# Stick-breaking: one head's sums over keys as plain fp32 products, the other head's as products of two rounded parts

## The chip, the core and the metric

The kernel runs on one core of one Trainium2 chip. Its engines run side by side and meet by semaphores: TensorE (PE, with its weight loads listed as PEld), VectorE (DVE), ScalarE (ACT), GpSimd (POOL) and the DMA queues. The metric is the device time of the whole program in microseconds (us), as the median of several runs.

## What is computed

The reference is a transformer block (two attentions and a mixture of experts) and behind it two hybrid layers. Each hybrid layer has a retention half and a stick-breaking half. Only the stick-breaking half is touched:

```python
def stick_breaking(q, k, v):          # 8 heads of 64, 1024 positions
    def block(args):                  # 128 queries at a time
        mask = key_pos[None, :] < t[:, None]
        z = jnp.einsum('bhqd,bhsd->bhqs', qi, k) * scale
        log_beta = jax.nn.log_sigmoid(z)
        log_keep = jnp.where(mask, jax.nn.log_sigmoid(-z), 0.0)
        suffix = lax.cumsum(log_keep, axis=3, reverse=True) - log_keep
        a = jnp.where(mask, jnp.exp(log_beta + suffix), 0.0)
        return jnp.einsum('bhqs,bhse->bhqe', a, v)
```

With softplus(z) = log(1 + exp(z)) the weight is exp(z - sum of softplus over the keys from this one up to the query). The sum over keys is what the change treats.

## The kernel before

`stick_breaking_phase` runs once in each of the two hybrid layers. Keys stand on the partitions, queries along the free axis. The work is cut into 48 units a layer: four pairs of heads; for each pair the upper half of the queries (half 1) and then the lower one (half 0); for each half the tiles of 128 keys from the last to the first. A unit holds both heads of the pair, so its tiles are 128 x 2 x up to 512. In half 1 the eight units are 128, 256, 384, 512, 512, 512, 512, 512 queries wide, in half 0 the four units are 128, 256, 384, 512 wide. Below, "unit 0" to "unit 11" are the units of a pair in this order; a "wide" unit is 512 wide.

What one unit needs, in the program's names:

- `score` (TensorE, L3011 and for tiles on the diagonal L3017): z = k.q in three products of rounded parts (fp32r: fp32 with a shortened mantissa), the two heads on the two halves of the rows.
- `copy_z` (ScalarE, L3087), `cap` (VectorE, L3151, min with 40), `exp` (ScalarE, L3093), `log` (ScalarE, L3099) and `soften` (VectorE, L3156, max with z): the softplus, in `soft`.
- The softplus is split in two fp32r parts: `hi`, head 0 by VectorE (in `soften`, L3160) and head 1 by ScalarE (`high`, L3106), and `lo` = soft - hi for both heads at once by VectorE (`split`, L3165).
- `add_up` (TensorE, L3025 and L3029) adds the triangle product of `hi` and `lo` to the running sum of each head in PSUM (`psT`), four matmuls.
- `weigh` (VectorE, L3172): z minus the sum; `weights` (ScalarE, L3111): exp of it.
- `carry` (TensorE, L3039) then adds what the triangle left out (`past_r`), four more matmuls of the same `hi` and `lo`, so that `psT` is right for the next key tile. The last unit of a half has no carry.
- `multiply` (TensorE, L3052): weights times v, in plain fp32; the two heads go to the two halves of the columns. After the last unit of a half, `gate_o` (VectorE, L3179) takes the product out of PSUM, and the next half's `multiply` waits for that (`o_taken`).

The order on each engine is written out by hand. For unit n: TensorE does add_up(n), multiply(n-1), in some units a `turn` (four transposes of the next pair's q or k, L2997), score(n+4), carry(n). ScalarE does exp(n+2), log(n+2), copy_z(n+3), weights(n), high(n+2), and `take` (L3079) where there was a turn. VectorE does weigh(n), soften(n+2) with its hi, cap(n+3), split(n+2), then `gate_o` or `lower` (L3143, the rest of what `take` took) where they fall due. A turn waits for the `lower` before it. `soft` has 2 buffers, `hi` and `lo` 3 each.

Of the kernel before, what the change touches and what calls it, by code (L numbers as in the profile page):

```python
# [5 lines left out]
F = mybir.dt.float32  # L6
# [7 lines left out]
P = 128  # L14
# [2887 lines left out]
def stick_breaking_phase(nc, k, tag, layer, proj, y, after):  # L2902
# [6 lines left out]
    with ExitStack() as stack:  # L2909
# [3 lines left out]
        ZB, SPLIT_B, LEAD = 4, 3, 2  # L2913
        z = [s_.sb(f"z{p}", [P, 2, CH]) for p in range(ZB)]
        soft, w = ([s_.sb(f"{n}{p}", [P, 2, CH]) for p in range(2)] for n in ("soft", "w"))
        hi, lo = ([s_.sb(f"{n}{p}", [P, 2, CH], R) for p in range(SPLIT_B)] for n in ("hi", "lo"))
# [9 lines left out]
        hi0_done, hi1_done, lo_done, summed, carried, weighed, w_done, product, o_taken = (s_.sem(n) for n in (  # L2926
            "hi0_done", "hi1_done", "lo_done", "summed", "carried", "weighed", "w_done", "product", "o_taken"))
# [37 lines left out]
        def wait_split_free(engine, n):  # L2965
# [23 lines left out]
        def _(pe):  # L2989
# [42 lines left out]

            def carry(n):
# [39 lines left out]
        def _(act):  # L3073
# [15 lines left out]
            def exp(n):  # L3089
                if n < N:  # L3090
                    ap = soft[n % 2][:, :, cols(n)]
# [3 lines left out]
            def log(n):  # L3095
                if n < N:
                    ap = soft[n % 2][:, :, cols(n)]
# [273 lines left out]
```

## Time and profile before

| | |
|---|---|
| median of 3 runs | 3125.47 us (3124.26 to 3129.9) |
| profiled execution, span | 3127.5 us |
| stick-breaking, layer 1, from its first scores to its last product | some 2087 to 2300 us |
| stick-breaking, layer 2 | some 2806 to 3020 us |
| TensorE, whole span | 2781.4 us busy (89%) |
| VectorE, whole span | 1788.2 us busy (57%) |
| ScalarE, whole span | 1243.1 us busy (40%) |

The two stretches are 14% of the span, and the rest of the program is not touched. A busy share is the time in which at least one instruction was under way; back-to-back instructions overlap by some tenths of a microsecond, so a phase's length is read from the start of its first instruction to the start of the next phase. The granted clock of TensorE is given as a share of 2.4 GHz: 1.00 is full, 0.50 is 1.2 GHz.

### The profile page before, as it was taken

The numbers are of one execution on the slowest core, as the hardware profiler recorded it, in microseconds if no ns is written. First come the engines' busy times: TensorE is split into PE (matmuls) and PEld (weight loads), VectorE is DVE, ScalarE is ACT, GpSimd is POOL, SyncE is SP. The second block draws the span as 40 slices with busy tenths as digits, with TensorE's granted clock in tenths as the row PEclk, the third lists the DMA queues.
The fourth block names the chain that finished last, engine by engine and source line by source line (L and its number), as shares of the span: only waits on it lengthen the run. The fifth ranks groups of instructions, "written<-read, shape, count | busy, mean of one in ns | idle before, by whom it ended". The sixth has DMA issues, their size and how long they took to land. (4 is left out here: it accounts for less than half of the span.)

```text
span 3127.5 us, 57146 instructions
## 1 busy us (share of the span) xinstructions
PE 2781.4 (89%) x22094; PEld 2182.9 (70%) x22094; DVE 1788.2 (57%) x3365; ACT 1243.1 (40%) x2263; POOL 311.1 (10%) x463
## 2 busy tenths in 40 slices
PE   8998896888977999999878999878888999978888
PEld 6787664666846877777667888765567888765557
DVE  4762787887251222222255677469865667559874
ACT  4332564776041100001064322258842322248861
POOL 0001563000031222222100000000000000000000
PEclk9999997999988999999989999989989999978989
DMA  5222664211377999999865233351035223260024
GB/s 192 81 74 98 216 176 147 67 48 50 104 286 272 378 374 378 380 374 378 323 225 170 68 105 111 112 174 28 1 125 178 68 88 108 89 203 28 14 80 143
DMA packets 226699, 509.23 MB, mean 163 GB/s; under 512 B 29376, under 2 KB 102016, under 8 KB 201824
## 3 DMA queue, kind: packets, MB, share of 16 engines
q1 hardware_dynamic: 202736, 448.67, 40.1%
q0 software_dynamic: 22640, 58.01, 6.8%
q8 instruction: 107, 1.75, 0.2%
q14 instruction: 64, 0.52, 0.1%
q10 hardware_dynamic: 1152, 0.27, 0.0%
HBM read 414.14 MB, written 93.66 MB: 162 GB/s over the span
## 5 line engine op out<-in xcount | busy, mean ns | idle before, releaser
L1933 PE MATMUL ps<-w_up,ex_xT 128*32 128x384 f32 x3072 | 344.0, 489 | 17.2 <-DMA w_up<-in_w_dram 16.4
L1935 PE MATMUL ps<-w_up,ex_xT 128*32 128x128 f32 x3072 | 348.0, 274 | 0.0
L1935 PEld LDWEIGHTS ps<-w_up,ex_xT 128*32 128x32 f32 x3072 | 330.9, 110 | 0.3
L1884 DVE TENSOR_TENSOR ex_hid<-ps,ex_act 32x128 f32<-32x128 f32 x96 | 28.2, 294 | 302.8 <-PE ps L1935 301.9
L927 ACT CAST next_w<-early 128x512 fp32r<-128x512 f32 x128 | 79.7, 623 | 256.6 <-PE ps L1245 219.4
L1960 PE MATMUL ps<-w_down,ex_hT 128*32 128x512 f32 (+1 forms) x1536 | 173.4, 491 | 7.5 <-DMA w_down<-in_w_dram 4.0
L1962 PE MATMUL ps<-w_down,ex_hT 128*32 128x256 f32 x768 | 173.6, 383 | 0.0
L1029 DVE TENSOR_TENSOR next_w<-early,next_w 128x512 fp32r<-128x512 f32 x128 | 88.3, 690 | 134.7 <-ACT next_w L927 133.8
L694 PE MATMUL ps<-mix_in_wh,mix_in_xh 128*128 128x512 f32 x384 | 152.8, 398 | 7.2 <-DVE mix_in_xl L474 3.7
L696 PE MATMUL ps<-mix_in_wh,mix_in_xl 128*128 128x512 f32 x384 | 151.0, 393 | 0.0
L695 PE MATMUL ps<-mix_in_wl,mix_in_xh 128*128 128x512 f32 x384 | 151.0, 393 | 0.0
L1933 PEld LDWEIGHTS ps<-w_up,ex_xT 128*32 128x32 f32 x3072 | 119.6, 110 | 28.3 <-DMA w_up<-in_w_dram 23.7
L1893 DVE COPY ex_y<-ps 32x256 f32<-32x256 f32 x96 | 41.0, 427 | 171.8 <-PE ps L1962 161.4
L298 POOL DMA_DIRECT2D x<-y x12 | 6.5, 540 | 1276.2 <-PE ps L674 1276.2
L3052 PE MATMUL ps<-stick_w,stick_v 128*64 128x512 f32 (+3 forms) x384 | 91.1, 556 | 38.0 <-DVE gT L3179 36.1
L1243 PE MATMUL ps<-next_w,in_sh 128*128 128x512 f32 x288 | 112.0, 389 | 0.0
L1244 PE MATMUL ps<-next_w,in_sh 128*128 128x512 f32 x288 | 112.0, 389 | 0.0
L1245 PE MATMUL ps<-next_w,in_sl 128*128 128x512 f32 x288 | 112.0, 389 | 0.0
L1846 ACT COPY ex_xT<-ps 128x768 f32<-128x768 f32 x33 | 26.4, 799 | 196.5 <-PE ps L1914 196.5
L3156 DVE TENSOR_TENSOR stick_soft<-stick_z,stick_soft 128x256 f32<-128x256 f32 (+2 forms) x96 | 91.7, 955 | 21.4 <-ACT stick_soft L3099 20.7
L1243 PE MATMUL ps<-next_w,next_x 128*128 128x512 f32 x256 | 102.2, 399 | 0.0
L1244 PE MATMUL ps<-next_w,next_x 128*128 128x512 f32 x256 | 101.3, 396 | 0.0
(510 smaller groups left out, 7449.8 us busy)
## 6 DMA issues: line engine op xcount, KB each, us to landing
w_up<-in_w_dram SPq DMA_DIRECT2D x128, 1024.0 KB, 15.5
w_down<-in_w_dram SPq DMA_DIRECT2D x64, 1024.0 KB, 15.6
proj<-in_st SPq DMA_DIRECT2D x104, 256.0 KB, 2.0
da_w_ada<-in_w_ada_dram SPq DMA_DIRECT2D x32, 768.0 KB, 4.4
in_right<-in_w_in_dram SPq DMA_DIRECT2D x16, 1024.0 KB, 5.3
early<-in_w_in_dram SPq DMA_DIRECT2D x14, 1024.0 KB, 5.5
x<-proj SPq DMA_DIRECT2D x24, 512.0 KB, 5.7
proj<-mix_in_out SPq DMA_DIRECT2D x40, 256.0 KB, 2.0
```

The source lines that it names most:

```text
L694: pe.matmul(o, xh[:, kt, tok], wb[0], start=(kt == 0), stop=False)
L695: pe.matmul(o, xh[:, kt, tok], wb[1], start=False, stop=False)
L696: last = pe.matmul(o, xl[:, kt, tok], wb[0], start=False, stop=(kt == KT - 1))
L1243: pe.matmul(o, h[:, j, cols], wh[:, n % RING, :], start=first, stop=False, skip_group_check=n >= PLAIN)
L1244: pe.matmul(o, h[:, j, cols], wl[:, n % RING, :], start=False, stop=False, skip_group_check=n >= PLAIN)
L1245: return pe.matmul(o, l[:, j, cols], wh[:, n % RING, :], start=False, stop=end, skip_group_check=n >= PLAIN)
L1933: pe.matmul(o[group(g), :], tokens[g], wh[j][:, q, 0:HM], start=first, stop=end)
L1935: last = pe.matmul(o[BR:P, g * HQ:(g + 1) * HQ], tokens[g], wh[j][:, q, HM:], start=first and g == 0, stop=end, skip_group_check=True)
L1960: pe.matmul(psY[group(g), cols], hT[:, q, group(g)], wy[j][:, i, cols], start=first, stop=end)
L1962: last = pe.matmul(psY[BR:P, g * YQ:(g + 1) * YQ], hT[:, q, group(g)], wy[j][:, i, YM:], start=first and g != 1, stop=end, skip_group_chec ...
L3052: end = pe.matmul(psO[a * DS:(a + 1) * DS, cols(n)], v[:, s, ch:ch + DS], w[n % 2][:, a, cols(n)], start=first(n), stop=last(n), skip_grou ...
L3156: dve.tensor_tensor(ap, z[n % ZB][:, :, cols(n)], ap, ALU.max).then_inc(softed, 1)
```

## The change

Head 1 of each pair is no longer split. `add_up` and `carry` multiply the softplus itself by the fp32 triangles (`upto`, `past`, taken from the loaded constants) in one plain fp32 product each, instead of two fp32r products each. Head 0 stays as it was. `high` on ScalarE disappears; `split` on VectorE works on one head; `hi` and `lo` shrink to one head; `soft`, which TensorE now reads until the carry, gets 4 buffers, and `cap` waits for the sums of four units back instead of for `high`.

```diff
-        ZB, SPLIT_B, LEAD = 4, 3, 2
+        ZB, SOFT_B, SPLIT_B, LEAD = 4, 4, 3, 2
@@ add_up(n)
-                for a in range(2):
-                    pe.wait_ge((hi0_done, hi1_done)[a], n + 1)
-                    pe.matmul(psT[:, a, cols(n)], upto_r[:], hi[n % SPLIT_B][:, a, cols(n)], start=first(n), stop=False,
-                              skip_group_check=True)
+                pe.wait_ge(softed, n + 1)
+                pe.matmul(psT[:, 1, cols(n)], upto, soft[n % SOFT_B][:, 1, cols(n)], start=first(n), stop=True, skip_group_check=True)
+                pe.wait_ge(hi_done, n + 1)
+                pe.matmul(psT[:, 0, cols(n)], upto_r[:], hi[n % SPLIT_B][:, cols(n)], start=first(n), stop=False, skip_group_check=True)
                 pe.wait_ge(lo_done, n + 1)
-                for a in range(2):
-                    end = pe.matmul(psT[:, a, cols(n)], upto_r[:], lo[n % SPLIT_B][:, a, cols(n)], start=False, stop=True,
-                                    skip_group_check=True)
-                end.then_inc(summed, 1)
+                pe.matmul(psT[:, 0, cols(n)], upto_r[:], lo[n % SPLIT_B][:, cols(n)], start=False, stop=True,
+                          skip_group_check=True).then_inc(summed, 1)
@@ carry(n)
-                for i, part_ in enumerate((hi, lo)):
-                    for a in range(2):
-                        end = pe.matmul(psT[:, a, cols(n)], past_r[:], part_[n % SPLIT_B][:, a, cols(n)], start=False, stop=(i == 1),
-                                        skip_group_check=True)
-                end.then_inc(carried, 1)
+                for part_ in (hi, lo):
+                    pe.matmul(psT[:, 0, cols(n)], past_r[:], part_[n % SPLIT_B][:, cols(n)], start=False, stop=part_ is lo, skip_group_check=True)
+                pe.matmul(psT[:, 1, cols(n)], past, soft[n % SOFT_B][:, 1, cols(n)], start=False, stop=True,
+                          skip_group_check=True).then_inc(carried, 1)
@@ ScalarE
-            def high(n):
-                if n < N:
-                    act.wait_ge(softed, n + 1)
-                    if n >= SPLIT_B:
-                        wait_split_free(act, n - SPLIT_B)
-                    act.copy(hi[n % SPLIT_B][:, 1, cols(n)], soft[n % 2][:, 1, cols(n)]).then_inc(hi1_done, 1)
@@ VectorE
             def cap(n):
                 if n < N:
                     dve.wait_ge(copied, n + 1)
-                    if n >= 2:
-                        dve.wait_ge(hi1_done, n - 1)
+                    if n >= SOFT_B:
+                        wait_sums_done(dve, n - SOFT_B)
...
             def split(n):
-                dve.wait_ge(hi0_done, n + 1)
-                dve.wait_ge(hi1_done, n + 1)
-                dve.tensor_tensor(lo[n % SPLIT_B][:, :, cols(n)], soft[n % 2][:, :, cols(n)], hi[n % SPLIT_B][:, :, cols(n)].bitcast(F),
+                dve.wait_ge(hi_done, n + 1)
+                dve.tensor_tensor(lo[n % SPLIT_B][:, cols(n)], soft[n % SOFT_B][:, 0, cols(n)], hi[n % SPLIT_B][:, cols(n)].bitcast(F),
                                   ALU.subtract).then_inc(lo_done, 1)
```

## Rows read from the trace of the kernel before

**Rows 1.** Busy time by stretch, both layers (us, engines, PEclk, DMA share, GB/s).

```profile
2087.00:2300.00 213.00, 179.62 (x944) 110.73 (x944) 182.95 (x261) 176.78 (x254) 0.00 (x0) 0.90 0.09 28
2806.00:3020.00 214.00, 184.88 (x944) 113.12 (x944) 183.22 (x262) 177.78 (x257) 0.00 (x0) 0.87 0.09 28
```

**Rows 2.** Groups by line and shape, layer 1: count, busy us, mean ns, idle before.

```profile
L3165 DVE TENSOR_TENSOR stick_lo<-stick_soft,stick_hi 128x1024 fp32r<-128x1024 f32 x24 | 29.4, 1223 | 1.9 <-ACT stick_hi L3106 0.7
...
L3165 DVE TENSOR_TENSOR stick_lo<-stick_soft,stick_hi 128x512 fp32r<-128x512 f32 x8 | 5.5, 692 | 0.6
```

**Rows 3.** Timeline of VectorE, one wide unit of the last pair: start us, us.

```profile
2268.33 1.22 DVE L3156 TENSOR_TENSOR stick_soft<-stick_z,stick_soft 128x1024 f32<-128x1024 f32 x1
2269.58 0.43 DVE L3160 CAST stick_hi<-stick_soft 128x512 fp32r<-128x512 f32 x1
2269.92 0.69 DVE L3151 TENSOR_SCALAR stick_soft<-stick_z 128x1024 f32<-128x1024 f32 x1
2270.57 1.23 DVE L3165 TENSOR_TENSOR stick_lo<-stick_soft,stick_hi 128x1024 fp32r<-128x1024 f32 x1
2271.71 1.21 DVE L3172 TENSOR_TENSOR stick_w<-stick_z,ps 128x1024 f32<-128x1024 f32 x1
2272.84 1.22 DVE L3156 TENSOR_TENSOR stick_soft<-stick_z,stick_soft 128x1024 f32<-128x1024 f32 x1
```

**Rows 4.** Timeline of ScalarE beside it: exp and log of the next unit.

```profile
2270.64 1.06 ACT L3093 ACTIVATE stick_soft<-stick_soft 128x1024 f32<-128x1024 f32 x1 [0.18 <-DVE stick_soft L3151]
2271.73 1.06 ACT L3099 ACTIVATE stick_soft<-stick_soft 128x1024 f32<-128x1024 f32 x1
```

**Rows 5.** Timeline of TensorE, wide units with a turn, third pair, full clock.

```profile
2216.51 0.66 PE L2997 MATMUL ps<-ident,stick_raw 128*128 128x128 f32 x4 [1.08 <-DVE stick_k_lo L3143]
...
2221.57 0.66 PE L2997 MATMUL ps<-ident,stick_raw 128*128 128x128 f32 x4 [0.64 <-DVE stick_k_lo L3143]
...
2222.97 0.68 PE L3039 MATMUL ps<-stick_hi,stick_past_r 128*128 128x512 f32 x2
...
2223.95 0.62 PE L3025 MATMUL ps<-stick_hi,stick_upto_r 128*128 128x512 f32 x2
...
2224.96 1.08 PE L3052 MATMUL ps<-stick_w,stick_v 128*64 128x512 f32 x4
2226.41 0.66 PE L2997 MATMUL ps<-ident,stick_raw 128*128 128x128 f32 x4 [0.38 <-DVE stick_q_lo L3143]
```

**Rows 6.** Timeline of TensorE, plain fp32 products elsewhere: 8 products, 16 instructions.

```profile
901.41 7.13 PE L1516 MATMUL ps<-rt_w_p,rt_pT 128*128 128x512 f32 x16 [0.68 <-ACT rt_pT L1473]
```

**Rows 7.** Who waited for the gate (L3179) in both layers: us, times.

```profile
  PE ps L3052: 36.1, 14
```

**Rows 8.** Timeline of TensorE after the gate of a lower half, third pair.

```profile
2238.05 0.44 PE L3052 MATMUL ps<-stick_w,stick_v 128*64 128x128 f32 x4 [2.46 <-DVE gT L3179]
...
2245.43 0.87 PE L3052 MATMUL ps<-stick_w,stick_v 128*64 128x384 f32 x4
```

**Rows 9.** Timeline of TensorE after the gate before the last pair.

```profile
2253.51 0.69 PE L3052 MATMUL ps<-stick_w,stick_v 128*64 128x128 f32 x4 [2.49 <-DVE gT L3179]
...
2255.71 0.79 PE L3039 MATMUL ps<-stick_hi,stick_past_r 128*128 128x256 f32 x2
...
2256.73 0.84 PE L3025 MATMUL ps<-stick_hi,stick_upto_r 128*128 128x384 f32 x2
...
2258.14 1.12 PE L3052 MATMUL ps<-stick_w,stick_v 128*64 128x256 f32 x4
```

**Rows 10.** Busy time by stretch after two gates (columns as in Rows 1).

```profile
2253.50:2258.00 4.50, 4.49 (x18) 3.12 (x18) 3.85 (x5) 4.06 (x6) 0.00 (x0) 0.50 0.00 0
...
2287.30:2298.00 10.70, 9.19 (x30) 5.53 (x32) 5.45 (x6) 3.67 (x5) 0.00 (x0) 0.55 0.00 0
```

**Rows 11.** Timeline of VectorE, two weighs of layer 1 that waited for TensorE.

```profile
2258.25 0.95 DVE L3172 TENSOR_TENSOR stick_w<-stick_z,ps 128x768 f32<-128x768 f32 x1 [0.72 <-PE ps L3029]
...
2295.45 1.22 DVE L3172 TENSOR_TENSOR stick_w<-stick_z,ps 128x1024 f32<-128x1024 f32 x1 [3.45 <-PE ps L3029]
```

More of the change, by code:

```diff
@@ L2912, in stick_breaking_phase @@
         q_hi, q_lo, k_hi, k_lo = ([s_.sb(f"{n}{p}", [P, SEQ], R) for p in range(2)] for n in ("q_hi", "q_lo", "k_hi", "k_lo"))
-        ZB, SPLIT_B, LEAD = 4, 3, 2
+        ZB, SOFT_B, SPLIT_B, LEAD = 4, 4, 3, 2
         z = [s_.sb(f"z{p}", [P, 2, CH]) for p in range(ZB)]
-        soft, w = ([s_.sb(f"{n}{p}", [P, 2, CH]) for p in range(2)] for n in ("soft", "w"))
-        hi, lo = ([s_.sb(f"{n}{p}", [P, 2, CH], R) for p in range(SPLIT_B)] for n in ("hi", "lo"))
+        soft = [s_.sb(f"soft{p}", [P, 2, CH]) for p in range(SOFT_B)]
+        w = [s_.sb(f"w{p}", [P, 2, CH]) for p in range(2)]
+        hi, lo = ([s_.sb(f"{n}{p}", [P, CH], R) for p in range(SPLIT_B)] for n in ("hi", "lo"))
+        upto, past = con[:, 1, :], con[:, 2, :]
         mask_r, upto_r, past_r, ident_r = (s_.sb(n, [P, P], R) for n in ("mask_r", "upto_r", "past_r", "ident_r"))
@@ L2925, in stick_breaking_phase @@
             "con_done", "turned", "taken", "lowered", "scored", "copied", "capped", "exped", "logged", "softed"))
-        hi0_done, hi1_done, lo_done, summed, carried, weighed, w_done, product, o_taken = (s_.sem(n) for n in (
-            "hi0_done", "hi1_done", "lo_done", "summed", "carried", "weighed", "w_done", "product", "o_taken"))
+        hi_done, lo_done, summed, carried, weighed, w_done, product, o_taken = (s_.sem(n) for n in (
+            "hi_done", "lo_done", "summed", "carried", "weighed", "w_done", "product", "o_taken"))
         block = s_.block()
@@ L2963, in turns_before, with wait_sums_done @@
             return 4 + sum(misc(m) is not None for m in range(n))
-        def wait_split_free(engine, n):
+        def wait_sums_done(engine, n):
             if last(n):
@@ L3090, in exp @@
                 if n < N:
-                    ap = soft[n % 2][:, :, cols(n)]
+                    ap = soft[n % SOFT_B][:, :, cols(n)]
                     act.wait_ge(capped, n + 1)
@@ L3123, in _ @@
                 log(n)
-                high(n)
             for n in range(N):
@@ L3129, in _ @@
                 weights(n)
-                high(n + LEAD)
                 if misc(n) is not None:
@@ L3148, in cap @@
                     dve.wait_ge(copied, n + 1)
-                    if n >= 2:
-                        dve.wait_ge(hi1_done, n - 1)
-                    dve.tensor_scalar(soft[n % 2][:, :, cols(n)], z[n % ZB][:, :, cols(n)], Z_TOP, None, ALU.min).then_inc(capped, 1)
+                    if n >= SOFT_B:
+                        wait_sums_done(dve, n - SOFT_B)
+                    dve.tensor_scalar(soft[n % SOFT_B][:, :, cols(n)], z[n % ZB][:, :, cols(n)], Z_TOP, None, ALU.min).then_inc(capped, 1)
             def soften(n):
-                ap = soft[n % 2][:, :, cols(n)]
+                ap = soft[n % SOFT_B][:, :, cols(n)]
                 dve.wait_ge(logged, n + 1)
@@ L3158, in soften @@
                 if n >= SPLIT_B:
-                    wait_split_free(dve, n - SPLIT_B)
-                dve.tensor_copy(hi[n % SPLIT_B][:, 0, cols(n)], soft[n % 2][:, 0, cols(n)]).then_inc(hi0_done, 1)
+                    wait_sums_done(dve, n - SPLIT_B)
+                dve.tensor_copy(hi[n % SPLIT_B][:, cols(n)], soft[n % SOFT_B][:, 0, cols(n)]).then_inc(hi_done, 1)
             def split(n):
-                dve.wait_ge(hi0_done, n + 1)
-                dve.wait_ge(hi1_done, n + 1)
-                dve.tensor_tensor(lo[n % SPLIT_B][:, :, cols(n)], soft[n % 2][:, :, cols(n)], hi[n % SPLIT_B][:, :, cols(n)].bitcast(F),
+                dve.wait_ge(hi_done, n + 1)
+                dve.tensor_tensor(lo[n % SPLIT_B][:, cols(n)], soft[n % SOFT_B][:, 0, cols(n)], hi[n % SPLIT_B][:, cols(n)].bitcast(F),
                                   ALU.subtract).then_inc(lo_done, 1)
```

2 lines of the change are left out of this document (1 added, 1 removed).

## The prediction

> **What bounds the kernel now.** The change lives in two stretches of some 213 us, one in each layer, so I read them alone. I took four views: busy time by stretch, to see which engines are near their limit; groups by shape, for the price of one instruction; the timelines of the three engines side by side, for what each waits for; and the granted clock. The first says that nobody has much room: in either stretch TensorE, VectorE and ScalarE are all busy for 177 to 185 of 213 us, and TensorE's clock was 0.90 and 0.87 of full [rows 1]. With three engines this close, work that is moved between them has to be costed on each, and in order.
>
> Three things set the pace in turn.
>
> First, the softplus loop. In a run of wide units VectorE starts one soften every 4.51 us (2268.33, 2272.84) [rows 3]. Inside lies a loop through two engines: soften 1.25 us to the start of its hi, 0.34 to the cap, the cap's 0.69, then exp starts (2270.64) [rows 4], 1.09 on the log starts, it runs 1.06, and the next soften follows 0.05 later: 1.25 + 0.34 + 0.69 + 0.03 + 1.09 + 1.06 + 0.05 = 4.51. VectorE's own work adds to the same: 1.25 + 0.34 + 0.65 + 1.14 + 1.13 = 4.51 [rows 3]. Two bounds fall together, so relieving one frees nothing. Neither the split nor the copy by ScalarE is in the loop.
>
> Second, VectorE alone, in the units that prepare the next pair. There a lower comes on top, and TensorE sits idle for it before its turn: 1.08, 0.64 and 0.38 us [rows 5]. That is the slack TensorE has in a pair.
>
> Third, TensorE. In these units it takes about 1.0 for the multiply (1.08 to its last end), 1.40 for the turn and a diagonal score of 256 (2221.57 to 2222.97), 0.98 for the carry (to 2223.95) and 1.01 for add_up (to 2224.96) [rows 5]: 4.4 us. And it alone sets the pace behind each gate: it stands still for the gate 14 times, 36.1 us in all, some 2.6 us each [rows 7]. After the gate it has multiply, score, carry and add_up to do before VectorE can weigh again, and often does them at half clock: behind the gate at 2253.5 the granted clock was 0.50 for 4.5 us, at the end of the layer 0.55 for 10.7 us [rows 10]. At 0.50 a carry of 256 takes 1.02 us (2255.71 to 2256.73) and an add_up of 384 takes 1.41 [rows 9].
>
> **The price of the new product.** Nothing in the stretch multiplies plain fp32 over 128 columns of weights, but another phase does: 8 products of 512 are 16 instructions and take 7.13 us from first start to last end [rows 6]. A single such instruction lasts 0.59 us and the next starts 0.43 after it, so a product holds the array for 2 x 0.43 = 0.86 us. The two fp32r products that it replaces take half of a carry's 0.98 or less: 0.23 each, 0.46 together [rows 5]. So each add_up and each carry of a wide unit grows by 0.40 us. It goes by passes: 0.29 for 384 queries, 0.19 for 256, nothing for 128, where a carry is bound by its loads. At half clock 512 queries cost 1.71 against 0.86, so +0.85; 384 +0.64; 256 +0.43. A pair has four carries of 512 and six add_ups of 512, and two of each smaller size for both: 10 x 0.40 + 4 x 0.29 + 4 x 0.19 = 5.9 us of TensorE a pair, 47 us in all. The question is how much of it shows.
>
> The bounds of this price: below, the plain products of multiply, four instructions in 1.08 us [rows 5], some 0.25 each, which would make the new product cost nothing more; above, 0.59 an instruction unpipelined, +0.72. I take 0.43, since rows 6 has the same shape (128 columns of weights, 512 moving) and multiply's pairs sit on separate column halves.
>
> The Trainium skill ("TensorE: Matmul & The Clock Gate", Back-to-back issue gap) gives 216 ns between matmuls of 512 at full clock; the fp32r products here stand 231 apart. By the page's figure the replaced pair is worth 0.43 us and not 0.46, and each term below grows by some 8%. The trace decides.
>
> **What is saved.** ScalarE loses one copy a unit, 0.6 us of a 4.5 us round. It was never in the softplus loop, so that buys nothing by itself. VectorE's split falls from 1223 to 692 ns in a wide unit [rows 2], -0.53. In the loop-bound units this is idle time gained and no more. In the three units with a lower it would be worth 0.5 each, if TensorE kept up. The wait of cap for sums four units back is covered: weigh(n) stands before cap(n+3) on VectorE and already needs the carry of unit n-1, so nothing queues behind it. Its cost is nothing. The extra buffers hold no one up.
>
> **The sum.** I walk the third pair by these lengths.
>
> (a) *Full clock, units 3 to 7.* In the chain of TensorE from the first of the three waited turns to the weigh of unit 7 there are six wide carries and add_ups: +2.37 (6 x 0.395). Against this stand its idle times: the first turn can start 0.76 earlier (the split before its lower is shorter by 0.54 and no longer waits 0.2 for ScalarE's hi), the idle 0.64 and 0.38 go. Net +2.37 - 1.78 = +0.6 at the weigh of unit 7. What is late next is the chain soften, cap, exp, log of units 9 to 11, which moves with it; at the weigh of unit 10 VectorE's shorter splits give back 0.4 to 0.5. Net +0.2 a pair, 8 pairs: +1.6 us.
>
> (b) *Behind the gates of the lower halves.* In the third pair TensorE works without a break from 2238.05 to 2245.43, with the clock at half in between [rows 8], and the weighs of units 10 and 11 wait for it. Everything added shows: carry 256 +0.43, add_up 384 +0.64, carry 384 +0.29, add_up 512 +0.40: +1.75. The last pair of each layer is counted under (d), so there are six such places; in all six the clock fell in the trace. That is some +1.6 each over (a).
>
> (c) *Behind the gates of the upper halves*, six places; in four the clock was at half, as in rows 9. The same four terms, +1.75; the gate comes 0.4 earlier since the split of 384 before it is shorter: +1.35. Where the clock stayed full the softplus loop hides it all.
>
> (d) *The end of each layer.* The last weigh of layer 1 waits 3.45 us for carry 384 and add_up 512 at half clock [rows 11]. +0.64 + 0.85 + 0.15 for the carry before: +1.6, bare, twice: +3.3.
>
> (e) *The start*, at half clock: +1.5 on TensorE, of which its idle of 1.2 before the carry of unit 2 hides most: +0.3, twice: +0.6.
>
> If the clock falls as often as before: 1.6 + 6 x 1.6 + 4 x 1.35 + 3.3 + 0.6 = 20.5. But TensorE will stand still less at the gates, 2.0 us in place of 2.6 (its add_up ends 0.2 later, the gate is 0.4 earlier), and is busier otherwise, so I take the half-clock stretches of (b) and (c) to come two times in three: 1.6 + 6.4 + 3.6 + 3.3 + 0.6 = 15.5, less 0.7 for the places that lose their low clock. So +15 us. Against the profiled execution, 3127.5, that is 3142.5; the median stands 2.0 below it, so I predict 3140.
>
> **The rivals.**
>
> *The clock holds (chance 0.22).* The idle at the gates gets short enough for the clock to stay up everywhere. Then (b) and (c) vanish and what the low clock cost before comes back: 4 x 0.5 us behind the upper gates, where a weigh waited 0.72 for TensorE [rows 11], and the end of the layer costs what it costs at full clock, about 0.3 less than before each. 1.6 - 2.0 - 0.6 + 0.6 = -0.4: 3125. For it speaks that TensorE is busier throughout; against it that in the trace the clock fell after most of the 2.5 us gaps, and 2.0 is not far off. The Trainium skill ("TensorE: Matmul & The Clock Gate", Why this matters for your kernels) advises to keep gaps between bursts short so as to keep the clock, and by its measure even the present gaps would be harmless; the rows behind them, at 0.50, say otherwise, so I give this rival no more.
>
> *The new product is cheap (chance 0.12).* This one ends on the faster side. If a plain instruction over 128 columns comes at the 0.25 us of multiply's, or the product is issued as one instruction and not two (the change would then not do what it says), TensorE loses nothing, and VectorE's 0.54 counts in the three units with a lower: 3 x 0.54 x 6 pairs = -9.7: 3116. It decides below 0.30 us an instruction; at 0.43 the four chains of (a) are already TensorE's. Rows 6 speaks against it.
>
> *More than I counted (chance 0.10).* The clock falls at all 12 gates, and each switch between plain and fp32r products costs 0.05 us as a first matmul after a pause does: 20.5 + 2 x 1.35 + about 4 = 27: 3152.
>
> The forecast itself has 0.56. A measurement of this kernel tells about 0.2% from no change, 6.3 us: below 3119.2 is faster, above 3131.7 slower. The forecast is slower in nearly all its spread, the rival with the costs too; of the clock rival a small part. Slower 0.64, same 0.24, faster 0.12. The range takes in the clock rival and most of the costly one: 3123 to 3151, leaving out the cheap product and the far end.
>
> **What would show it.** In the changed kernel: two plain instructions a product, 0.43 apart; carry plus add_up of a wide unit 2.76 us in place of 1.98; the split at 690 ns; the idle before the turns gone, with VectorE idle before weigh in its place; softens in plain wide runs still 4.5 us apart; ScalarE idle more. Gaps at the gates near 2.0 us, and behind them a clock of 0.50 in most. The last weigh of a layer waiting 5 us. I am wrong if softens come closer than 4.5 us in wide runs, if the product costs under 0.35 an instruction, or if the clock stays up behind the gates.

## The result and the profile after

The changed kernel takes 3131.53 us (median of 12 executions, 3126.25 to 3138.47). The kernel before, executed beside it, takes 3126.8 us (12 executions, 3120.98 to 3130.65). The ratio is 1.0019 with a 95% interval of 1.0011 to 1.0028. So the change costs some 5 to 6 us: on the forecast side of no change, inside the range of 3123 to 3151, but about a third of the +15 that was predicted. By the prediction's own bound of 0.2% it counts as no change, though only just: the interval lies on both sides of that bound and clear of 1.

The profiled execution of the changed kernel has a span of 3135.0 us against 3127.5, 7.5 us more; at 3136.74 us that is itself a high one among its executions, so the ledger below shows more than the medians do. The two stretches of stick-breaking, in the view of busy time by stretch (us, then TensorE, its weight loads, VectorE, ScalarE, GpSimd, granted clock, DMA share, GB/s):

```profile
2087.00:2310.00 223.00, 202.53 (x963) 113.21 (x962) 165.32 (x265) 161.43 (x215) 0.00 (x0) 0.92 0.09 27
2806.00:3030.00 224.00, 201.44 (x968) 113.06 (x968) 164.77 (x265) 162.16 (x215) 0.58 (x2) 0.93 0.09 28
```

Against [rows 1] TensorE is busy for 39 us more (202.53 + 201.44 against 179.62 + 184.88), VectorE for 36 us less and ScalarE for 31 us less, in windows 10 us longer. The clock of the stretches rose from 0.90 and 0.87 to 0.92 and 0.93.

The price of the parts, from the groups by line and shape around layer 1 (count, busy us, mean ns, idle time before them and its releaser):

```profile
L3027 PE MATMUL ps<-stick_soft,stick_con 128*128 128x512 f32 x48 | 24.5, 592 | 0.0
L3156 DVE TENSOR_TENSOR stick_lo<-stick_soft,stick_hi 128x512 fp32r<-128x512 f32 x24 | 16.4, 684 | 0.0
L3163 DVE TENSOR_TENSOR stick_w<-stick_z,ps 128x1024 f32<-128x1024 f32 x24 | 29.2, 1217 | 21.2 <-PE ps L3031 21.1
```

48 plain instructions for 24 wide units are two a product, as forecast. The split is down to 684 ns. The new cost is in the last row: 24 wide weighs waited 21.1 us for TensorE's last sum, where the same group of the kernel before waited 6.5.

How a product is paid for is seen in the timeline of TensorE (start us, length us), third pair, full clock, a unit's carry, the next one's add_up, and what follows:

```profile
2222.31 0.45 PE L3039 MATMUL ps<-stick_hi,stick_past_r 128*128 128x512 f32 x1
2222.60 0.40 PE L3039 MATMUL ps<-stick_lo,stick_past_r 128*128 128x512 f32 x1
2222.83 1.02 PE L3040 MATMUL ps<-stick_soft,stick_con 128*128 128x512 f32 x2
2223.69 1.02 PE L3027 MATMUL ps<-stick_soft,stick_con 128*128 128x512 f32 x2
2224.14 0.79 PE L3029 MATMUL ps<-stick_hi,stick_upto_r 128*128 128x512 f32 x1
2224.78 0.40 PE L3031 MATMUL ps<-stick_lo,stick_upto_r 128*128 128x512 f32 x1
2225.10 1.08 PE L3052 MATMUL ps<-stick_w,stick_v 128*64 128x512 f32 x4
2226.11 0.65 PE L2999 MATMUL ps<-ident,stick_raw 128*128 128x128 f32 x4
```

From the carry's start to multiply's start are 2.79 us (2222.31 to 2225.10), where [rows 5] has 1.99 (2222.97 to 2224.96). The carry's plain product holds the array for 0.86 us (2222.83 to 2223.69). No idle time stands before the turn any more; the kernel before had 0.38 to 1.08 there [rows 5].

VectorE in the same stretch, four weighs in a row and what lies between the last two:

```profile
2225.36 1.21 DVE L3163 TENSOR_TENSOR stick_w<-stick_z,ps 128x1024 f32<-128x1024 f32 x1
...
2230.44 1.22 DVE L3163 TENSOR_TENSOR stick_w<-stick_z,ps 128x1024 f32<-128x1024 f32 x1 [0.87 <-PE ps L3031]
...
2235.82 1.22 DVE L3163 TENSOR_TENSOR stick_w<-stick_z,ps 128x1024 f32<-128x1024 f32 x1 [1.87 <-PE ps L3031]
...
2238.36 0.42 DVE L3156 TENSOR_TENSOR stick_lo<-stick_soft,stick_hi 128x256 fp32r<-128x256 f32 x1
2238.69 0.41 DVE L3163 TENSOR_TENSOR stick_w<-stick_z,ps 128x256 f32<-128x256 f32 x1
```

The units with a turn now take 5.08 and 5.38 us, and VectorE waits in them for TensorE. Behind the last unit of a half the next weigh comes 2.87 us later (2235.82 to 2238.69).

The same engine in wide units without a turn, last pair of layer 1:

```profile
2271.22 1.23 DVE L3148 TENSOR_TENSOR stick_soft<-stick_z,stick_soft 128x1024 f32<-128x1024 f32 x1 [0.48 <-ACT stick_soft L3099]
2272.48 0.43 DVE L3152 CAST stick_hi<-stick_soft 128x512 fp32r<-128x512 f32 x1
2272.91 0.69 DVE L3143 TENSOR_SCALAR stick_soft<-stick_z 128x1024 f32<-128x1024 f32 x1
2273.52 0.68 DVE L3156 TENSOR_TENSOR stick_lo<-stick_soft,stick_hi 128x512 fp32r<-128x512 f32 x1
2274.12 1.21 DVE L3163 TENSOR_TENSOR stick_w<-stick_z,ps 128x1024 f32<-128x1024 f32 x1
2275.82 1.23 DVE L3148 TENSOR_TENSOR stick_soft<-stick_z,stick_soft 128x1024 f32<-128x1024 f32 x1 [0.48 <-ACT stick_soft L3099]
...
2280.33 1.22 DVE L3148 TENSOR_TENSOR stick_soft<-stick_z,stick_soft 128x1024 f32<-128x1024 f32 x1 [0.49 <-ACT stick_soft L3099]
```

Softens still come 4.5 us apart (4.60 and 4.51 here), and the half microsecond that the shorter split saved has become idle time before each. The softplus loop holds this run, as forecast.

Then the gates. Who waited for gate_o in both layers (us, times), against [rows 7]:

```profile
  PE ps L3052: 27.7, 14
```

TensorE behind the gate of the lower half of the third pair, and busy time by stretch there, behind an upper gate, and at the end of either layer:

```profile
2243.40 0.69 PE L3052 MATMUL ps<-stick_w,stick_v 128*64 128x128 f32 x4 [1.87 <-DVE gT L3170]
...
2246.82 1.49 PE L3027 MATMUL ps<-stick_soft,stick_con 128*128 128x384 f32 x2
```

```profile
2243.40:2249.00 5.60, 5.60 (x22) 3.82 (x24) 2.91 (x6) 3.06 (x6) 0.00 (x0) 0.50 0.01 3
2207.40:2211.00 3.60, 3.58 (x22) 2.19 (x22) 3.01 (x5) 2.67 (x4) 0.00 (x0) 1.00 0.00 0
2295.30:2303.50 8.20, 8.18 (x26) 4.72 (x26) 3.77 (x5) 2.35 (x3) 0.00 (x0) 0.63 0.00 0
3015.90:3022.80 6.90, 5.47 (x24) 3.12 (x25) 3.71 (x5) 2.39 (x3) 0.00 (x0) 1.00 0.01 2
```

TensorE stood 1.98 us at a gate on average (27.7 / 14), the forecast being 2.0. After 1.87 us of it the clock was 0.50 for at least 5.6 us in the first row. But behind the upper gate at 2207 the clock stayed full, and so it was at the end of layer 2. In the kernel before, the ends of both layers ran at half clock:

```profile
2287.30:2295.40 8.10, 7.52 (x26) 5.11 (x26) 4.23 (x5) 2.61 (x4) 0.00 (x0) 0.50 0.00 0
3007.60:3015.50 7.90, 7.48 (x26) 5.07 (x26) 4.23 (x5) 2.54 (x4) 0.00 (x0) 0.50 0.01 2
```

And the last weighs of the two layers of the changed kernel waited less than the 3.45 us of [rows 11], not more:

```profile
2303.57 1.22 DVE L3163 TENSOR_TENSOR stick_w<-stick_z,ps 128x1024 f32<-128x1024 f32 x1 [3.07 <-PE ps L3031]
...
3022.91 1.22 DVE L3163 TENSOR_TENSOR stick_w<-stick_z,ps 128x1024 f32<-128x1024 f32 x1 [2.68 <-PE ps L3031]
```

**Where the 7.5 us lie.** A ledger of the starts of the weighs shows it. In each layer I take the time from the first turn to the first weigh ("start"), then, for each of the four pairs, from the weigh of one unit to that of another; the last pair of a layer ends with its last gate. The forecast is that of the profiled sum, put in the same places (its +0.6 and then -0.4 of step (a), eight times, are spread over units 3 to 8 and 8 to 11; two of the six upper gates of step (c) lie in the last pairs, though all six are put in units 0 to 3).

| us, both layers | before | after | difference | forecast |
|---|---|---|---|---|
| start | 26.0 | 24.9 | -1.1 | +0.6 |
| units 0 to 3, six pairs | 80.1 | 79.1 | -1.0 | +3.6 |
| units 3 to 8, six pairs | 134.3 | 139.3 | +5.0 | +3.6 |
| units 8 to 11, six pairs | 73.0 | 80.7 | +7.7 | +4.0 |
| unit 11 to the next pair's 0, six | 19.9 | 17.2 | -2.7 | 0 |
| last pair of each layer | 100.2 | 99.8 | -0.4 | +3.7 |
| sum | 433.5 | 441.0 | +7.5 | +15.5 |

The sum is the whole difference of the two profiled spans; the rest of the program took 2694.0 us in both.

### The profile page after: what moved, and what is told of

Read it like the earlier page. It is cut to its first block and busy times, and to the rows that moved or that the text cites. A ratio compares the mean times of both kernels' runs of the same rounds, so it can differ in the third digit from the quotient of the medians.

```text
span 3135.0 us, 56860 instructions
## 1 busy us (share of the span) xinstructions
PE 2810.1 (90%) x22094; PEld 2178.9 (70%) x22094; DVE 1746.7 (56%) x3365; ACT 1203.9 (38%) x2167; POOL 310.9 (10%) x463
## 5 line engine op out<-in xcount | busy, mean ns | idle before, releaser
L3163 DVE TENSOR_TENSOR stick_w<-stick_z,ps 128x256 f32<-128x256 f32 (+2 forms) x96 | 91.0, 948 | 51.5 <-PE ps L3031 51.4
L3052 PE MATMUL ps<-stick_w,stick_v 128*64 128x512 f32 (+3 forms) x384 | 85.7, 525 | 31.1 <-DVE gT L3170 27.7
L3104 ACT ACTIVATE stick_w<-stick_w 128x256 f32<-128x256 f32 (+2 forms) x96 | 81.2, 846 | 60.0 <-DVE stick_w L3163 59.8
L1243 PE MATMUL ps<-next_w,next_x 128*128 128x512 f32 x256 | 103.0, 403 | 0.0
## 6 DMA issues: line engine op xcount, KB each, us to landing
w_up<-in_w_dram SPq DMA_DIRECT2D x128, 1024.0 KB, 15.5
```

Source lines behind the costliest of these rows:

```text
L1243: pe.matmul(o, h[:, j, cols], wh[:, n % RING, :], start=first, stop=False, skip_group_check=n >= PLAIN)
L3163: dve.tensor_tensor(w[n % 2][:, :, cols(n)], z[n % ZB][:, :, cols(n)], psT[:, :, cols(n)], ALU.subtract).then_inc(weighed, 1)
```

## The experiments

Each kernel was executed 4 to 12 times beside the kernel before, on one chip for each set of runs; the kernel before gave medians of 3125.57 to 3127.17. Ratios are to it, with their 95% intervals. Two kinds of scatter matter for reading them: between executions of one kernel some 5 to 8 us either way, and in the profiles the program outside the two stretches took 2686 to 2700 us, though nothing in it differs. So the ledger, which has only the two stretches, is given beside the medians.

**The saving without its cost.** `soften` writes a rounded softplus (`soft_r`, four buffers), and head 1 is summed by two fp32r products as before the change, the first over `soft_r`, the second over head 0's `lo`, which is zero here, since it is the rounded softplus less itself. So TensorE has the work of the kernel before, and VectorE and ScalarE that of the changed one. Both heads' sums are thus those of the rounded softplus; what the rounding drops is left out.

```diff
-                pe.matmul(psT[:, 1, cols(n)], upto, soft[n % SOFT_B][:, 1, cols(n)], start=first(n), stop=True, ...)
+                pe.matmul(psT[:, 1, cols(n)], upto_r[:], soft_r[n % SOFT_B][:, 1, cols(n)], start=first(n), stop=False, ...)
...
+                for a in range(2):
+                    end = pe.matmul(psT[:, a, cols(n)], upto_r[:], lo[n % SPLIT_B][:, cols(n)], start=False, stop=True, ...)
```

> Takes the relief without the cost: ScalarE's copy is gone and VectorE splits one head only, as in the changed kernel, but TensorE keeps two fp32r products for head 1, so its work is that of the kernel before. (soften writes head 1's softplus already rounded; the second product multiplies a zero part, so the sums of both heads come from rounded softplus and the output is less exact.) Theory A, the relief is worth time of its own: VectorE's split is on the path in the units with a lower (periods 5.32, 5.06, 4.84 in the trace of before) and behind the last unit of each half (3.32), some 0.5 us in each of five places of a pair: 2.0 to 2.5 us a pair, so about -16 us, 3111. Theory B, what my prediction said of the loop-bound units holds nearly everywhere and the relief only shows in the units with a lower: -10 us or less, 3117 to 3127.

Measured: 3108.24 us, ratio 0.9939 (0.9925 to 0.9952), so -17.3 us. The saving is far from nothing. In the ledger (433.5 to 417.9) the units 3 to 8 are 10.2 us shorter, unit 11 to 0 is 2.7 shorter, the last pairs 4.1, the start 1.1 and units 0 to 3 1.5; units 8 to 11 are 4.1 longer.

**The cost without its saving.** The kernel before, with head 1 summed by the plain products of the change and four buffers of `soft`; both heads are still rounded and split, head 1's parts being unused.

```diff
-                for a in range(2):
-                    pe.wait_ge((hi0_done, hi1_done)[a], n + 1)
-                    pe.matmul(psT[:, a, cols(n)], upto_r[:], hi[n % SPLIT_B][:, a, cols(n)], start=first(n), stop=False,
...
+                pe.wait_ge(softed, n + 1)
+                pe.matmul(psT[:, 1, cols(n)], upto, soft[n % SOFT_B][:, 1, cols(n)], start=first(n), stop=True, ...)
+                pe.wait_ge(hi0_done, n + 1)
+                pe.matmul(psT[:, 0, cols(n)], upto_r[:], hi[n % SPLIT_B][:, 0, cols(n)], start=first(n), stop=False, ...)
```

> Takes the cost without the relief: head 1 goes through plain fp32 products of the softplus, but ScalarE and VectorE still round and split both heads as before (the parts of head 1 are computed and not used). Theory A, cost and relief are separate and about add up to the changed kernel's +5: with -16 from the relief the cost is about +20, 3147. Theory B, relief nearly nothing: the cost is +5 to +10, 3132 to 3137.

Measured: 3146.96 us, ratio 1.0063 (1.0049 to 1.0077), so +21.4 us. The kernel computes 10 x 0.40 + 4 x 0.29 + 4 x 0.19 = 5.9 us more a pair on TensorE, 47 in all, and less than half of that shows. It shows in units 3 to 8 (+8.5 in the ledger) and 8 to 11 (+11.6).

The two halves make up the whole: -17.3 + 21.4 = +4.1, measured +5 to 6. By place they don't add up (units 3 to 8: -10.2 + 8.5, measured +5.0; units 8 to 11: +4.1 + 11.6, measured +7.7), as the saving only counts where TensorE is not the later one, and as the clock fell in different places in each. That the two errors, +6.7 and -8.0, nearly cancel in the sum is chance.

**The clock held, changed kernel.** At each gate TensorE, rather than stand idle, multiplies eight products of 512 into a bank that nobody reads.

```diff
+                if n > 1 and first(n - 1):
+                    pe.wait_ge(lowered, turns_before(n))
+                    for _ in range(8):
+                        pe.matmul(psM, upto_r[:], hi[n % SPLIT_B][:], start=True, stop=True, skip_group_check=True)
                 if n > 0:
                     multiply(n - 1)
```

> The changed kernel, with eight idle products of 512 (1.85 us of TensorE) into an unused bank while TensorE waits for each gate, where it stood still for 1.9 us. Theory clock: what the change costs is the half clock behind the gates, which the filler prevents: in the trace it cost 1.3 us at five of six lower gates and 1.3 at two of six upper ones, and more at one, so some -9 to -11 us against the changed kernel, 3121, and the granted clock of the stretches rises from 0.92 to 0.97 or more. Rival pace: the longer products cost at full clock too; the time stays at 3129 to 3132.

Measured: 3120.15 us, ratio 0.9981 (0.9971 to 0.999): 11.4 us less than the changed kernel. The filling and what follows it, timeline of TensorE at the same gate as above, and the stretches (with shorter windows, since they end earlier):

```profile
2237.18 2.01 PE L3065 MATMUL ps<-stick_hi,stick_upto_r 128*128 128x512 f32 x8
2239.21 0.44 PE L3052 MATMUL ps<-stick_w,stick_v 128*64 128x128 f32 x4
...
2241.12 0.81 PE L3027 MATMUL ps<-stick_soft,stick_con 128*128 128x384 f32 x2
```

```profile
2087.00:2300.00 213.00, 204.10 (x1006) 115.36 (x1005) 163.80 (x264) 159.18 (x211) 0.00 (x0) 0.97 0.09 28
2806.00:3014.00 208.00, 200.37 (x981) 112.67 (x981) 161.22 (x259) 156.30 (x201) 0.00 (x0) 0.98 0.08 24
```

With the array busy to within 0.02 us of the multiply, the plain product of 384 takes 0.81 us where it took 1.49 above, and the stretches' clock is 0.97 and 0.98.

**The clock held, kernel before.** The same with ten products.

> The kernel before, with ten idle products (2.3 us) at each gate, where TensorE stood still for 2.5 us. Theory clock: the products of before are short enough that a low clock behind a lower gate was hidden; behind upper gates it cost 0.5 us four times, at the ends about 1: -3 to -4 us, 3123. If the filler gains as much here as in the changed kernel (9 to 11 us), the clock is no part of the difference between the two kernels.

Measured: 3114.71 us, ratio 0.9957 (0.9944 to 0.997), 10.9 us less than without. The clock of its stretches:

```profile
2087.00:2300.00 213.00, 188.01 (x1022) 117.53 (x1022) 184.56 (x264) 179.25 (x260) 0.54 (x1) 0.96 0.10 30
2806.00:3010.00 204.00, 179.55 (x987) 111.28 (x987) 180.48 (x255) 174.49 (x247) 0.43 (x1) 0.98 0.07 20
```

The forecast of -3 to -4 us was thus a miss. By the medians both kernels pay some 11 us for the clock behind their gates, so the low clock is a cost that they share, and the difference is there without it: 3120.15 - 3114.71 = +5.4. The ledger of the profiled executions is less even: 13.3 us for the changed kernel (441.0 to 427.7), 8.3 for the one before (433.5 to 425.2), which leaves +2.5, and would leave 3.7 if one start of a layer in the kernel before had not taken 14.2 us there and 13.0 elsewhere. At full clock the periods of the eleven steps of a pair and the one to the next add up to 50.7 us in the changed kernel and 50.3 in the one before: +0.43 a pair, where the forecast had +0.2.

**Score ahead of the gated multiply.** TensorE waits for the gate with the next score still to do; here it does that first. In the changed kernel and in the one before:

```diff
-                if n > 0:
+                gate = n > 1 and first(n - 1)
+                if n > 0 and not gate:
                     multiply(n - 1)
...
                     score(n + LEAD + 2)
+                if gate:
+                    multiply(n - 1)
```

> The changed kernel; in the unit behind each gate TensorE does the next score before the multiply that waits for the gate, not after it, so the wait shrinks by a score (0.8 to 0.9 us at full clock) and as much leaves the chain behind the gate. Theory A, behind the gates TensorE's chain sets the time and half clock lengthens it: half-clock places get fewer and each chain is shorter: -8 to -12 us against the changed kernel, 3120 to 3124. Rival: as the filler runs left every pair at 50.7 us with the clock held, and the softplus loop takes over there, only the clock part (at most 11) can come; if the clock still falls, -3.

> The same order in the kernel before. The filler gained 11 us there; the same theory gives -8 to -12, 3115 to 3118. If the difference to the changed kernel stays near +5, the clock behind the gates is a common cost of both kernels and not what separates them, which is the part of my prediction that the filler runs have already put in doubt.

Measured: 3122.36 (0.9987; 0.9978 to 0.9997) and 3120.77 us (0.9979; 0.997 to 0.9988). Gains of 9 us to the changed kernel, as expected, and of 5 to the one before (3126.04 beside it), less than the 8 to 12 expected. The two kernels differ by 1.6 us here in the medians, 2.5 in the ledger (428.2 and 425.7), as with the filling. Two different ways of shortening the gaps thus leave the changed kernel 1.6 to 5.4 us behind.

**The softplus loop.** In the loop of [rows 3, 4] the copy to `hi` stands ahead of cap, and exp waits for cap. This kernel is the first of this section with the two exchanged.

```diff
             def soften(n):
...
+
+            def high(n):
                 dve.wait_ge(softed, n + 1)
...
                 cap(n + LEAD + 1)
                 if n + LEAD < N:
+                    high(n + LEAD)
                     split(n + LEAD)
```

> The relief without the cost, and on VectorE the cap of the next unit moved ahead of the copy that makes hi: the softplus loop gets shorter by that copy's 0.34 us. Theory loop: with TensorE at 3.9 us and VectorE at 4.0 a wide unit, the loop's 4.51 is the only bound left; softens of wide runs come every 4.17 us, and some 20 places in a layer that run at 4.51 give 0.34 each, -10 to -13 us against the relief alone (3108), 3096. Rival: another bound stands close to 4.5 (ScalarE with its weights, or the handshakes); then softens stay 4.4 or more apart and the time moves by less than 3 us.

Measured: 3087.29 us, ratio 0.9876 (0.9859 to 0.9893), 21 us less than with the copy first. The softens, timeline of VectorE in wide units of the third pair:

```profile
2196.38 1.22 DVE L3153 TENSOR_TENSOR stick_soft_r<-stick_z,stick_soft 128x1024 fp32r<-128x1024 f32 x1 [0.15 <-ACT stick_soft L3102]
...
2200.42 1.23 DVE L3153 TENSOR_TENSOR stick_soft_r<-stick_z,stick_soft 128x1024 fp32r<-128x1024 f32 x1 [0.29 <-ACT stick_soft L3102]
...
2204.47 1.23 DVE L3153 TENSOR_TENSOR stick_soft_r<-stick_z,stick_soft 128x1024 fp32r<-128x1024 f32 x1
```

They are 4.04 and 4.05 us apart in place of 4.51. That the loop held these units was thus right, and the copy taken out of it is worth more than all the rest, if VectorE has room. It gave twice what was expected (3096, softens 4.17 apart): with the copy between them cap started 1.25 + 0.34 = 1.59 us after soften [rows 3], without it 1.14 (2196.38 to 2197.52), so the loop lost 0.45 us and not 0.34. By the ledger (417.9 to 394.3) little of it lies in units 3 to 8 (2.5 us); units 0 to 3 give 6.5, units 8 to 11 7.4 and the last pairs 6.9, and part of that is the clock: behind the gates of the lower halves units 9 to 11 take 6.2 to 9.0 us in one profile. In the kernel before it has none (its own work is 4.51 too), which is what "two bounds fall together" meant.

**Towards a faster kernel.** Five more kernels. First the kernel before with the score ahead and gate_o ahead of split on VectorE:

```diff
-                if n + LEAD < N:
-                    split(n + LEAD)
                 if n > 0 and last(n - 1):
                     gate_o(halves_before(n) - 1, n - 1)
+                if n + LEAD < N:
+                    split(n + LEAD)
```

> The kernel before with both orders moved: score ahead of the multiply that waits for the gate, and gate_o ahead of the split on VectorE, so that the gate opens 0.9 to 1.1 us earlier. A candidate to beat both kernels. Theory A: -12 to -16 us, 3111 to 3114, with TensorE's wait at the gates under 1 us and the clock of both stretches at 0.96 or more. Rival: split is late then and add_up behind it waits for lo; no more than the score order alone.

Measured: 3123.24 us (0.9992; 0.998 to 1.0003). A miss by 10 us: the earlier gate adds nothing to the earlier score. Its ledger is 427.7 against 425.7 without: units 8 to 11 of the last pairs take 25.5 us as in the kernel before, where the score ahead alone has 22.6. The traces show the clock there. No score is left to put ahead in the last half. With the score ahead alone the clock of layer 1's end was 0.50 from some 2281 to 2284 us and full again for the last carry and add_up; with gate_o ahead too it was 0.50 from 2288 to past the last weigh, as in the kernel before. The last weigh of layer 1 in the two:

```profile
2287.35 1.22 DVE L3175 TENSOR_TENSOR stick_w<-stick_z,ps 128x1024 f32<-128x1024 f32 x1 [1.98 <-PE ps L3029]
```

```profile
2295.36 1.22 DVE L3175 TENSOR_TENSOR stick_w<-stick_z,ps 128x1024 f32<-128x1024 f32 x1 [3.45 <-PE ps L3029]
```

So 2.9 us of what the score ahead gave the kernel before in its profile lie where that edit leaves the order as it was; what differs there is how long the clock was low.

Then the kernel before with cap first, four `soft` buffers and the filling:

> The kernel before with the filler of ten products at the gates, cap moved ahead of the copy that makes hi, and four softplus buffers. Theory of three bounds: the loop falls to 4.17 us, but VectorE and ScalarE each have 4.51 us of work in a wide unit of this kernel, so nothing is gained over the filler alone (3114.7): 3112 to 3116, softens in wide runs still 4.5 apart. If it falls as the run with relief did (21 us), the bounds of the engines were read wrong.

Measured: 3106.42 us (0.9934; 0.9921 to 0.9947), 8.3 us better than filling alone, where nothing was expected. Its softens in wide runs are still some 4.5 us apart, as VectorE's work is the same. The gain lies in the narrower units (0 to 3: 74.4 against 79.1; 8 to 11: 65.8 against 68.3), where VectorE has room and the loop alone sets the pace.

The changed kernel with cap first and the filling:

> The changed kernel with the filler of eight products and cap ahead of hi. The loop is 4.17 and VectorE has 4.0, but TensorE has 4.7 in a wide unit. Theory: TensorE is the bound that is left; units 4 to 7 keep their 4.5 to 5.4 us, only units whose score or carry is narrow get faster: -4 to -9 us against the filler alone (3120), 3111 to 3116. So the place of the bound, not the relief as such, decides what the same edit is worth: 21 us without the plain products, under 9 with them.

Measured: 3114.08 us (0.9956; 0.9943 to 0.9968), 6 us better than filling alone, as expected. Units 3 to 8 give nothing (they are longer, 141.4 against 137.7): with the loop out of the way TensorE holds them, at 5.05 to 5.39 us a unit.

Plain products in every second unit only, both tricks:

```diff
+        def plain(n):
+            return n % 2 == 0
```

> A version meant to beat both: head 1 by plain products in every second unit only (0, 2, 4, 6, 8, 10 of a pair), two rounded parts in the others, cap ahead of hi, filler of eight products. Per wide unit on average VectorE has 4.25 us, ScalarE 4.2, TensorE 4.3 (multiply 1.0, score 0.9, carry 1.2, add_up 1.2), the loop 4.17: balanced at 4.3. Theory of three bounds: 46.5 to 48.5 us a pair in place of 50.2, 3093 to 3103. Rival: the alternation makes each unit wait for the slower engine of its kind, and it ends at 3110 or more, no better than the filler alone.

Measured: 3105.06 us (0.9929; 0.9915 to 0.9943). Just short of its range. Periods of 5.41, 4.53, 4.84 and 4.44 us follow each other in the third pair. The rival was that each unit waits for its slower engine; the trace bears it out for the last of the four alone, where the weigh waits 0.92 us for TensorE (2227.88). In the three before it VectorE goes from one instruction to the next, but for 0.27 and 0.21 us in which it waits for ScalarE's `hi` in the units that are split. So VectorE still holds the units with a lower.

Last, plain products in just those units behind which VectorE is late and TensorE is not: 0, 1, 5, 8 and 9 of a pair, nine products of filling.

```diff
+        def plain(n):
+            return n % PER in (0, 1, 5, 8, 9)
```

> Plain products only where the traces say that VectorE's split or its wait for ScalarE's copy is on the path and TensorE has room: units 0, 1, 8 and 9 (128 and 256 wide, product +0 to +0.19 us) and unit 5 (+0.4 in add_up and in carry, under the lower), the others in two rounded parts; cap ahead of hi, filler of nine products. Theory of three bounds: the unit behind each last unit falls from 3.32 to 2.87 us twice a pair, as in every run with the relief, and the first unit with a lower by 0.3 to 0.5: -1.2 us a pair against the kernel of before with cap ahead and filler (3106), 3095 to 3099. Rival: TensorE, later by 0.2 to 0.8, gives it all back behind the lowers and at the gates: 3104 or more, like the version with every second unit.

Measured: 3102.03 us, ratio 0.9919 (0.9906 to 0.9933) to 3126.92: 25 us faster than the kernel before and 29 faster than the changed one, and, cap first and the gates filled in all three, 4 faster than the one way throughout (3106.42) and 12 faster than the other (3114.08). The 4 us are the least sure: the intervals of the two ratios overlap, but the ledger is 7.5 us shorter (406.8 against 414.3). The price of a half's end, timeline of VectorE:

```profile
2271.50 1.22 DVE L3197 TENSOR_TENSOR stick_w<-stick_z,ps 128x1024 f32<-128x1024 f32 x1 [1.23 <-PE ps L3043]
...
2274.03 0.42 DVE L3186 TENSOR_TENSOR stick_lo<-stick_soft,stick_hi 128x256 fp32r<-128x256 f32 x1
2274.37 0.41 DVE L3197 TENSOR_TENSOR stick_w<-stick_z,ps 128x256 f32<-128x256 f32 x1
```

2.87 us from weigh to weigh, as in the changed kernel, against 3.32 with both heads split. It was forecast at 3095 to 3099, a miss by 3; units 0 to 1 and 8 to 9 took 4.58 us each and not 4.32.

## Why the prediction was right and wrong

**Right: the prices.** Two instructions a product and 0.86 us for it, so +0.40 for each of the wide add_ups and carries: carry plus add_up went from 1.99 to 2.79, forecast 2.76. The Trainium skill ("TensorE: Matmul & The Clock Gate", Back-to-back issue gap) with the 216 ns that it gives for isolated matmuls would have made the growth 2 x 0.43 = 0.86; the trace has 0.80, the 2 x 0.40 that follow from the 231 ns of the rows. The split at 684 ns (690), the gates at 1.98 us (2.0), the idle before the turns gone and VectorE waiting in its place all came as said. The rival of the cheap product fell with the first of these, and the one of a cost in switching between the kinds of product too: in the timeline above the plain instructions follow without a break, and the carry takes 1.38 us (2222.31 to 2223.69), just 0.40 more than the 0.98 of [rows 5].

**Right: the bound.** The softplus loop holds the plain wide units at 4.5 us; cap first moved it to 4.05, and that alone was worth 21 us once VectorE was relieved. TensorE holds the last two units with a turn, at 5.08 and 5.38 us. Units 3 to 8 were forecast at +3.6 and gave +5.0; with the clock held in both kernels +3.4 (137.7 against 134.3). That this is so near has luck in it: from the weigh of unit 3 to that of unit 7 the third pair grew by 1.06 us (20.09 against 19.03), where step (a) has +0.6, and the 0.45 behind unit 7, which step (a) does not have, took it back.

**Wrong, and most of the miss: the steps of the clock, (c) to (e).** Of the 15.5 us of the sum, 13.9 were work done behind a gate, at the end or at the start of a layer, and 7.5 of that lay in steps that did not come:

- (c), upper gates, +3.6: measured -1.0 in units 0 to 3, and some +1.6 later, in units 3 to 8, behind the two where it fell. (Two of the six places lie in the last pairs and are counted there.) The step said that half clock comes back two times in three where it was before. It was there at four of six in the kernel before and at two of six in the changed one. The price was off too: from unit 0 to unit 8 half clock cost the changed kernel 1.3 us over full clock (37.28 against 35.98) and the kernel before 0.5 (36.0 against 35.5), so it is 0.8 a place over (a), where the step had 1.35. What failed is the carrying over of a frequency. That shorter gaps are the reason is not shown, and two runs speak against it: of the twelve inner gates the clock fell behind ten in the kernel before (gaps of 2.5 us), behind ten with the saving alone (2.1), behind eight with the cost alone (2.3) and behind seven in the changed kernel (1.9). The two with the longer products have fewer.
- (d), the ends, +3.3: measured -0.4 for the last pairs altogether, -0.9 from unit 8 on. The step took half clock at both ends as given, since both had it. It came to 0.63 at one and stayed at 1.00 at the other. The last weighs waited 3.07 and 2.68 us, not the 5 that were forecast.
- (e), the start, +0.6: measured -1.1. The saving alone gives the same -1.1.

(b), the lower gates, went the other way: half clock came at five of six places, forecast four of six. Four of the five took 1.3 us more than the same place of the kernel before, near the 1.6 - 0.4 of (b) and (a), and one 2.75 more; over the one that kept full clock they took 1.6 and 3.1 (units 9 to 11). Units 8 to 11 gave +7.7 for the +4.0. Of (a) the -0.4 in these units did not come: with the clock held in both kernels they are 0.5 longer a pair (71.2 against 68.3).

The rival "the clock holds" was half of the truth, then: its 3125 is 6.5 below the measured 3131.5, the forecast's 3140 is 8.5 above it.

**Wrong: "relieving one frees nothing".** That was right of the wide units without a turn and said too broadly. The first experiment has the saving at -17.3 us. The prediction had the units with a lower, 3 x 0.54 a pair, 9.7 us, in its rival; they gave some 7.5 (units 3 to 8, -10.2, less the 2.7 behind unit 7). What it did not have is the end of a half. There the next weigh is of 128 queries and waits for nothing but VectorE's own row of soften, hi, cap and split, so the shorter split and the wait for ScalarE's `hi` come off bare: 3.32 to 2.87 us, behind unit 7 of eight pairs and unit 11 of six: 14 x 0.45 = 6.3 us. The last six are the -2.7 of the ledger. In the kernel before, third pair, behind unit 7:

```profile
2230.08 1.22 DVE L3172 TENSOR_TENSOR stick_w<-stick_z,ps 128x1024 f32<-128x1024 f32 x1
...
2232.79 0.69 DVE L3165 TENSOR_TENSOR stick_lo<-stick_soft,stick_hi 128x512 fp32r<-128x512 f32 x1
2233.40 0.41 DVE L3172 TENSOR_TENSOR stick_w<-stick_z,ps 128x256 f32<-128x256 f32 x1
```

I had walked the units one by one and priced only those with a lower and those behind a gate.

So the whole is two large terms against each other, 21.4 - 17.3. In its own terms the prediction had 10.4 us of saving (0.76 + 0.4 a pair in (a), 0.4 at four gates two times in three in (c)) and so 25.9 of cost: the saving too small by 6.9 and the cost too large by 4.5, which together is a miss of 11.4 against the sum of the two halves. Its remainder of +15 hung on how often the clock falls.

**What stays open.** How much of the +5 is the clock. With it held, the two kernels differ by 5.4 us in the medians and 2.5 in the ledger, with the scores ahead by 1.6 and 2.5. So of the some 5 us measured, between 0 and 3 may be the clock's; in the ledger of the two profiled executions it is 5.0 of the 7.5. The counts of slow places are from one execution of each kernel, and they need not be the same in the next: of the twelve executions of the changed kernel the shortest had a mean granted clock of 0.956 (3126.25 us), the longest one of 0.952 (3138.47 us). Why the clock fell at some gates and not at others is open, and so is why one lower gate cost 2.75 us and the others 1.3.

## What to carry to other kernels

Split a change in two and run both halves, the saving without its cost and the cost without its saving: here they were -17 and +21 us, and the +5 of the whole told nothing of either. Use the dear product only where its engine is idle and the relieved one is late (with cap first and filled gates that is 4 us faster than never and 12 faster than always), and look first for the loop through two engines: one copy moved out of it was worth 21 us, more than the whole saving, and 8 where VectorE was not relieved. Don't carry a count of slow-clock places over to a kernel whose gaps differ; price the sum with none and with all of them, and give both.

## What the runs showed of the hardware

A gap of 1.87 us on TensorE was followed by a granted clock of 0.50 for at least 5.6 us (the gate at 2243.4). With eight unused products, 2.01 us long, at each of the 14 gates the clock was 1.00 behind all of them, and 11 us came back. The Trainium skill ("TensorE: Matmul & The Clock Gate", Why this matters for your kernels) says to keep gaps short and by its measure would have let these pass; they were not harmless here, and not always harmful either, as the upper gate at 2207 shows. A plain fp32 product over 128 columns of weights takes 0.86 us, where two over 64 columns each, side by side on the two column halves, take 1.01 together (the four instructions of multiply, 2225.10 to 2226.11): a plain product of a head is 0.5 us there and 0.86 here. Whether that comes of the partner on the other half or of the fewer columns is not shown: no run here has a product over 64 columns by itself.
